# A product-key layer whose first query product is taken from the unnormed stream, with root and shift applied to its sums

## The diff under test

The product of query piece 0 no longer reads h. It reads the stream with the gain on it, `x * amp`, in a high part (ScalarE, Copy with a scale) and a low part (VectorE), written chunk by chunk while the output projection still runs. Two more columns carry the shift's high and low parts, so that the product also gives `W^T shift`. VectorE adds up the squares, TensorE sums them over the partitions in one matmul in the middle of the product, and VectorE then multiplies the sums of the product by the root and adds the shift's product. Keys are multiplied for one tile of tokens at a time. h, its parts and `h_nat` are now made behind that: VectorE scales the 8 chunks ahead of the search, ScalarE writes h and its high part behind the scores of the first head, VectorE makes the low parts behind the first eight experts, and the high part of weight piece 25 (the piece of queries 1) comes behind `h_nat` on ScalarE. The ten matmuls that nothing reads (`unread`) are dropped, and VectorE no longer writes chunks 2, 4 and 6 of h.

```diff
             def peer():                                   # TensorE
                 m, E = A[2], sig[2, "ffn", "tensor"]
-                mean_square("f2", E, m["sq"], DC)
-                unread("f2", E, 10, 7)
+                def raw_queries():
+                    ps = [bank(f"raw_q:{j}", RAW_AT + j) for j in range(2)]
...
+                    for c in range(DC):
...
+                        if c == 6:
+                            mean_of_sum("f2", E, bank("ms:f2", MEAN_AT), m["sq"][:, 0, :])
+                        pe.wait_ge(*at(f"raw_high:{c}"))
+                        product(w_high, m["raw_high"], c, T + 2)
+                        pe.wait_ge(*at(f"raw_low:{c}"))
+                        mm = product(w_high, m["raw_low"], c, T)
+                        if c % 4 == 3:
+                            mm.then_inc(split[2].read, 1)
+                        mm = product(w_low, m["raw_high"], c, T + 2)
+                    mm.then_inc(*used.up("raw_q"))
...
                 def queries(i):
-                    columns_of_parts(2, "peer_q", i, h_high, m["h_low"], None if i else "f2", 4 + 2 * (i % 2))
+                    if i == 1:
+                        pe.wait_ge(*at("parts:f2:7"))
+                    columns_of_parts(2, "peer_q", i, h_high, m["h_low"], None, 4 + 2 * (i % 2))
...
-                queries(0)
-                turned_rows_of_h(0)
+                raw_queries()
                 pe.wait_ge(keys_in, 16)
-                keyed(0, 5)
-                for i in range(1, 4):
+                for t in range(TT):
+                    keyed_first(t)
+                for i in range(4):
                     turned_rows_of_h(i)
                 for i in (1, 2):
                     queries(i)
...
+            def residual_raw(V, m, gate):                  # VectorE, in place of residual
+                sq = m["sq"]
+                for i in range(4):
+                    ve.wait_ge(*at(f"out2:{i}"))
+                    ps = bank_of(f"out2:{i}")
+                    for j in range(2):
...
+                        ve.scalar_tensor_tensor(xT[:, c, :], ps[:, j * T:(j + 1) * T], gate[:, c:c + 1], xT[:, c, :],
+                                                ALU.mult, ALU.add).then_inc(*V.up(*names))
+                    if i == 1:
+                        for c in range(4):
+                            raw_low(V, m, c)
+                        ve.wait_ge(*at("sq:f2:3"))
+                        tt(V, sq[:, 0:2, :], sq[:, 0:2, :], sq[:, 2:4, :], ALU.add)
+                    if i == 2:
+                        lows(FRONT + 24, 2)
+                        for c in (4, 5):
+                            raw_low(V, m, c)
...
+                for c in (6, 7):
+                    raw_low(V, m, c)
+                for c in (6, 7):
+                    ve.wait_ge(*at(f"sq:f2:{c}"))
+                    wait_own(V)
+                    tt(V, sq[:, 0, :], sq[:, 0, :], sq[:, c, :], ALU.add, *(["sum:f2"] if c == 7 else []))
...
             def peer():                                    # VectorE
-                scaled_parts("f2", V, m, xT[:, :, :], m["sq"], m["h_low"])
-                lows(FRONT + 25, 2)
...
+                def first_queries():
...
+                    ve.wait_ge(*at("raw_q"))
+                    ve.tensor_reduce(bias, raw[:, :, T:T + 2], AX_X, ALU.add).then_inc(*V.up())
+                    ve.wait_ge(*at("rs:f2"))
+                    for t in range(TT):
+                        o = slice(t * P, (t + 1) * P)
+                        dst = m["pqT"][:, 0:2, o]
+                        tt(V, dst, raw[:, :, o], m["rs"][:, o].unsqueeze(1).to_broadcast([P, 2, P]), ALU.mult, ...)
+                        wait_own(V)
+                        tt(V, dst, dst, bias.unsqueeze(2).to_broadcast([P, 2, P]), ALU.add, f"pq_sb:0:{t}")
+                def scaled_f2(first, last):
+                    for c in range(first, last):
+                        tt(V, m["sq"][:, c, :], xT[:, c, :], m["rs"], ALU.mult, f"scaled:f2:{c}")
+                def parts_of_f2():
+                    for c in range(DC):
+                        low_parts("f2", V, hT, h_high, m["h_low"], c, "high:f2")
+                    lows(FRONT + 25, 2)
...
                     experts(0, 8, 8, ["expert:0:half"], 1)
+                    parts_of_f2()
                     low_half(2 * FRONT + 52, 2)
                     low_half(2 * FRONT + 53, 2)
...
+                first_queries()
+                scaled_f2(0, DC)
                 searched_first()
                 searched(1, first_beside)
...
             def peer():                                    # ScalarE
-                squares("f2", A_, xT, m["sq"], 4, "x_mixed2:{}".format)
-                highs(FRONT + 24, 2)
-                squares("f2", A_, xT, m["sq"], DC, "x_mixed2:{}".format, 2)
-                highs(FRONT + 25, 2)
+                def raw_high(c):
+                    act(A_, m["raw_high"][:, c, 0:T], xT[:, c, :], ACT.Copy, f"raw_high:{c}", scale=amps[2][:, 1, c:c + 1])
...
+                for i in range(4):
+                    for c in (2 * i, 2 * i + 1):
+                        sc.wait_ge(*at(f"x_mixed2:{i}" if c % 2 else f"x_first2:{i}"))
+                        raw_high(c)
+                    for c in (2 * i, 2 * i + 1):
+                        square_of(c)
+                    if i == 1:
+                        highs(FRONT + 24, 2)
                 root("f2", A_, m)
-                shifted_parts("f2", A_, m["sq"], amps[2][:, 1, :], mod_cols(2, 3), "gains:mod2")
...
-                queries(0)
-                rows_of_h(0)
                 scores_of_keys(0)
-                for i in range(1, 4):
+                shifted_parts("f2", A_, m["sq"], amps[2][:, 1, :], mod_cols(2, 3), "gains:mod2")
+                for i in range(4):
                     rows_of_h(i)
+                highs(FRONT + 25, 2)
                 highs(FRONT + 26, 2)
                 queries(1)
                 scores_of_keys(1)
```

More of the change, by code:

```diff
@@ L67 @@
 DIAGS = 4
-WHOLE_BY_VECTOR = (2, 4, 6)
+RAW_AT, MEAN_AT = 0, 7
 BY_VECTOR = 12
@@ L676, in plan @@
                 m["y_nat"] = hT[:, :, :].rearrange("p (t a) n -> p t (a n)", t=TT)
+                wide = DC * (T + 2)
+                m["raw_high"] = work_head[:, m["scratch"]:m["scratch"] + wide].rearrange("p (c n) -> p c n", c=DC)
+                m["raw_low"] = work_head[:, m["scratch"] + wide:m["scratch"] + wide + DC * T] \
+                    .rearrange("p (c n) -> p c n", c=DC)
+                m["query_bias"] = m["shares"][:, 0:2]
             if stage == 3:
@@ L1621, in peer, with product @@
                 m, E = A[2], sig[2, "ffn", "tensor"]
-                mean_square("f2", E, m["sq"], DC)
-                unread("f2", E, 10, 7)
+                def raw_queries():
+                    ps = [bank(f"raw_q:{j}", RAW_AT + j) for j in range(2)]
+                    k, begun = split[2].k("peer_q"), set()
+                    def product(w, x, c, n):
+                        for j in range(2):
+                            at0 = c % 4 * 256 + j * P
+                            mm = pe.matmul(ps[j][:, 0:n], w[:, at0:at0 + P], x[:, c, 0:n], start=(j not in begun),
+                                           stop=True, skip_group_check=True)
+                            begun.add(j)
+                        return mm
+                    for c in range(DC):
+                        q = split[2].turn_of(k, c // 4)
+                        w_high, w_low = high_halves[:, q % HIGHS, :], split[2].at(ring_parts, q)
+                        if c % 4 == 0:
+                            pe.wait_ge(split[2].low, q + 1)
+                        if c == 6:
[8 more added lines that the diff above has]
+                    mm.then_inc(*used.up("raw_q"))
                 def turned_rows_of_h(i):
@@ L1629, in turned_rows_of_h @@
                         t, c = i // 2, 4 * (i % 2) + j
+                        if i < 2:
+                            pe.wait_ge(*at(f"h:f2:{c}"))
                         mm = pe.transpose(ps[:, j * P:(j + 1) * P], hT[:, c, t * P:(t + 1) * P], ident[:, :])
@@ L1645, in keyed, with keyed_first @@
                     mm.then_inc(*E.up(f"ps:{i}"))
+                def keyed_first(t):
+                    ps = bank(f"ps:0:{t}", 5 - t)
+                    pe.wait_ge(*at(f"pq_sb:0:{t}"))
+                    for j in range(2):
+                        mm = pe.matmul(ps[:, j * P:(j + 1) * P], m["pqT"][:, j, t * P:(t + 1) * P], m["keys"][:, j, :],
+                                       start=(j == 0), stop=True, skip_group_check=True)
+                    mm.then_inc(*E.up(f"ps:0:{t}"))
                 def values_of(g):
@@ L1994, in scaled_parts @@
                 ve.wait_ge(*at(f"rs:{tag}"))
-                if tag == "f2":
-                    ve.wait_ge(*at("gains:mod2"))
                 for c in range(DC + 2):
@@ L2001, in scaled_parts @@
                         tt(V, sq[:, c, :], src[:, c, :], m["rs"], ALU.mult, f"scaled:{tag}:{c}")
```

(65 more changed lines are left out.)

## The computation

```python
def _rmsnorm(x, g):                      # the norm, as both blocks use it
    return x * rsqrt(mean(x * x, -1) + 1e-6) * g

h = _rmsnorm(x, g_ffn[l]) * (1.0 + sc_f) + sh_f
x = x + gt_f * _peer(h, w_peer_q[l], peer_sub_keys[l], peer_u[l], peer_v[l])

def _peer(h, w_q, sub_keys, u_tab, v_tab):
    q = (xt @ w_q).reshape(n, PEER_HEADS, 2, PEER_QDIM // 2)       # xt is h, n = 256 tokens
    s = jnp.einsum('nhpd,phkd->nhpk', q, sub_keys)                 # 128 keys a half
    s1, i1 = lax.top_k(s[:, :, 0], K)                              # K = 16
    s2, i2 = lax.top_k(s[:, :, 1], K)
    comb = s1[..., :, None] + s2[..., None, :]
    top_s, pos = lax.top_k(comb.reshape(n, PEER_HEADS, K * K), K)  # -> experts
    gate = jax.nn.softmax(top_s, axis=-1)
    a = jax.nn.gelu(jnp.einsum('nd,nhkd->nhk', xt, u_tab[experts]))
    return jnp.einsum('nhk,nhkd->nd', gate * a, v_tab[experts])
```

## Baseline

| what | value |
|---|---|
| time, median of 3 executions | 2552.57 us (2550.93 to 2556.01) |
| profiled execution: span | 2550.8 us |
| TensorE / VectorE / ScalarE / GpSimd busy | 92% / 51% / 38% / 11% |
| DMA moved | 885.08 MB, mean 347 GB/s |
| last matmul of the mixer's output projection ends | 1545.4 us |
| first addend of h is scaled by the root (VectorE) | 1549.83 us |
| query piece 0 multiplied | 1551.63 to 1558.2 us |
| table of keys: DMA issued, time to landing | 1546.60 us, 7.5 us |
| query pieces 1 and 2 multiplied | 1561.13 to 1567.1 us, 1568.70 to 1574.7 us |

### Its profile

The page is one execution under the profiler, slowest core; times in us unless marked ns, Lnnn a source line. Parts: engine busy times, 40 slices in busy tenths (PEclk is TensorE's granted clock), DMA queues, the critical chain, the costliest instruction groups (busy, mean ns, idle before and its releaser), DMA issues.

```text
span 2550.8 us, 41793 instructions
## 1 busy us (share of the span) xinstructions
PE 2346.9 (92%) x15831; PEld 1529.0 (60%) x15832; DVE 1299.6 (51%) x3184; ACT 973.7 (38%) x2128; POOL 287.0 (11%) x283
## 2 busy tenths in 40 slices
PE   7999989999999999999999999998788777899998
PEld 5679955555555555555477798552222322398997
DVE  2678632222222222222256667776666665567785
ACT  3454321222211111111144455554344444456774
POOL 0000000000000000000000002444444444100000
PEclk9999999999999999999999999999999999999999
DMA  7758799999999999999967557999999999833553
GB/s 299 291 218 318 291 409 416 428 428 428 428 428 429 428 400 376 429 429 428 421 227 313 209 206 291 420 421 421 421 422 421 421 421 422 350 136 138 178 185 133
DMA packets 94202, 885.08 MB, mean 347 GB/s; under 512 B 10480, under 2 KB 10480, under 8 KB 11376
## 3 DMA queue, kind: packets, MB, share of 16 engines
q1 hardware_dynamic: 54144, 594.57, 57.6%
q0 software_dynamic: 39920, 288.65, 27.4%
HBM read 882.13 MB, written 1.05 MB: 346 GB/s over the span
## 4 chain that ended last, share of the span: by engine, by line
PE 58%; DMA 30%; DVE 5%; ACT 4%; issue 2%; POOL 1%; SPq 0%; ACTq 0%; DVEq 0%; POOLq 0%
PE psum L896 16%; DMA weight_ring<-in_moe_pairs 14%; DMA work<-in_uv,work 13%; PE psum L1193 10%; PE psum L1205 7%; PE psum L1652 7%; PE psum L1746 2%; DMA weight_ring<-in_stream 2%; PE psum L919 2%; PE psum L1147 2%; PE psum L1168 1%; ACT work L3126 1%; PE psum L745 1%; DVE work L2758 1%; DMA work<-in_moe_pairs 1%
## 5 line engine op out<-in xcount | busy, mean ns | idle before, releaser
L1652 PE MATMUL psum<-work 128*128 128x512 f32 x1024 | 499.9, 621 | 114.5 <-ACT work L3618 114.4
L1652 PEld LDWEIGHTS psum<-work 128*128 128x128 f32 x1024 | 180.6, 192 | 424.6 <-ACT work L3618 274.9
L2758 DVE CUSTOM_DVE_ANT_0 work<-work 128x1024 f32<-128x1024 f32 x256 | 313.4, 1224 | 212.6 <-DMA work<-in_uv,work 212.2
L2386 DVE TENSOR_TENSOR work<-psum,work 128x256 f32<-128x256 f32 x132 | 56.1, 425 | 676.4 <-PE psum L1179 676.4
L1193 PE MATMUL psum<-work 128*64 128x256 f32 x3168 | 365.2, 383 | 22.0 <-DMA work<-in_moe_pairs 17.3
L1962 DVE TENSOR_TENSOR ring_parts<-weight_ring,peer_parts 128x1024 fp32r<-128x1024 f32 x226 | 270.5, 1221 | 133.8 <-ACT peer_parts L3194 109.3
L3818 POOL DMA_INDIRECT work<-in_uv,work x256 | 274.5, 1072 | 377.1 <-PE psum L1652 340.2
L1193 PEld LDWEIGHTS psum<-work 128*64 128x64 f32 x3168 | 224.8, 137 | 153.1 <-issue 41.2
L3194 ACT ACTIVATE peer_parts<-weight_ring 128x1024 fp32r<-128x1024 f32 x225 | 231.3, 1053 | 217.2 <-DMA weight_ring<-in_stream 123.0
L1205 PE MATMUL psum<-weight_ring,work 128*64 128x512 f32 x1056 | 244.2, 599 | 15.4 <-DMA weight_ring<-in_moe_pairs 9.3
L3356 ACT ACTIVATE work<-psum 128x256 f32<-128x256 f32 x132 | 50.5, 383 | 331.2 <-PE psum L1193 331.2
(11 more groups left out here) (384 smaller groups left out, 3172.9 us busy)
## 6 DMA issues: line engine op xcount, KB each, us to landing
work<-in_moe_pairs SPq DMA_DIRECT2D x96, 2048.0 KB, 23.4
weight_ring<-in_stream SPq DMA_DIRECT2D x182, 1024.0 KB, 5.0
weight_ring<-in_moe_pairs SPq DMA_DIRECT2D x64, 2048.0 KB, 23.8
chunkbuf<-in_moe_pairs SPq DMA_DIRECT2D x32, 2048.0 KB, 22.4
work<-in_by_vector POOLq DMA_DIRECT2D x12, 1024.0 KB, 8.8
work<-in_uv,work POOLq DMA_INDIRECT x256, 22.6
work<-in_rows POOLq DMA_DIRECT2D x1, 1248.0 KB, 14.0
xT<-in_x POOLq DMA_DIRECT2D x1, 1024.0 KB, 12.2
```

Source lines behind the costliest of these rows:

```text
L1652: mm = pe.matmul(psum[:, 2 * t + h, :], m["diag"][:, g % DIAGS, :], m["rows_of_uv"][row_place[g]][:, D + h * 512:D + (h + 1) * 512], start ...
L2386: ve.tensor_tensor(tb, psum[:, 6, 0:256].rearrange("p (q k) -> p q k", q=4), m["b_gu"][:, slice(b0, b0 + 4) if q is None else bass.ds(b0, ...
L2758: ve.tensor_tensor_reduce(row, row, m["h_nat"][:, t, :], 1.0, 0.0, ALU.mult, ALU.add, m["score"][:, g:g + 1]).then_inc(pick_s, 1)
```

## On the chip

New time over old: 1.0032, so close to no change.

| what | before | changed |
|---|---|---|
| time, median of 9 executions | 2552.02 us | 2558.64 us |
| ratio of the changed kernel to the one before | | 1.0032, 95% interval 1.0023 to 1.0041 |
| profiled execution: its own time, span | 2550.8 us (span) | 2561.20 us, 2559.4 us |
| DMA rate from 1580 to 1640 us | 421 GB/s | 338 GB/s |
| mean granted TensorE clock | 0.992 | 0.987 |

What follows compares the result with a forecast made beforehand. The prediction took the expert layer to be bound by the gathers on the DMA. Its terms, -3.7 - 2.4 + 6 + 1.5 = +1.4 us, led to a stated 2553.5 us, range 2547 to 2560 us.

Steps and rivals of the forecast that it cites:

- What bounds the layer: Expert layer: bound by the gathers, with DMA engines nearly idle before the search, then full at 420 GB/s far into it.
- The gain from an earlier search and gather 0: First search in the expert layer: root, h and shift leave its way, so it starts near 1556.8, 3.7 us earlier.
- The keys: Ahead of the first search: keys, issued behind the residual, land near 1555 us and just don't bind.
- The load of query weights: DMA at the expert layer's start: a ring load moves out of the full stretch, gaining about 2.4 us.
- The loss: Behind the first search: pieces 1, 2 and first value product slip about 6 us each; DMA idles about 6 us.
- 1 or 2 us more at piece 3: Query piece 3, after two value products: its 5.73 us leave the DMA idle again, counted as 1.5 us in the sum.
- A piece was priced at 5.73 us: Query pieces on TensorE: 5.73 us is a piece's price; piece 0 was to run about 6.2 us from 1545.4.
- The way named for a slower end: Pieces 3 to 7: DMA runs dry again at each, 6 us more, 2560 us; a slower result had chance 0.21.
- The sum itself: Whole kernel: -3.7 - 2.4 + 6 + 1.5 = +1.4 us, no change that counts, forecast as 2553.5 us.

## Review

### Why the prediction was wrong

The forecast was 2553.5 us and no change that counts; the measured median was 2558.64 us, 0.32% slower (interval 0.23% to 0.41%), at the upper edge of the range of 2547 to 2560 us. The main cause: TensorE's first product with gathered values came 8.2 us later (42.5 instead of 34.2 us behind the end of the output projection), since h, its transposes and query pieces 1 and 2 now stood behind the first search. The eight places for rows were full and none came free, and the gathers, which bound the layer, lost 11.8 us of transfer time between 1580 and 1640 us (338 instead of 421 GB/s). With h, its parts and the high part of piece 25 put back ahead of the search and the first query product still taken from the unnormed stream, the ratio was 1.0011 (0.9999 to 1.0022), and the DMA ran on without a hole.

- What bounds the layer: the DMA, which the change could only start sooner or leave idle. Right. With the first eight gathers held back by 6.7 us, the changed kernel took 2558.13 us, no more than without that; an earlier start is worth nothing where the gathers run dry behind it.
- The gain from an earlier search and gather 0, 3.7 us: it held as forecast. The search started at 1556.83 us, and gather 0 came at 1558.89 instead of 1562.60 us; from the end of the output projection it is 4.6 us.
- The keys, said to land near 1555 us and just not to bind: they landed at 1554.9 us, and the search didn't wait for them, since VectorE was scaling chunks until 1556.9 us. But TensorE did. It stood idle for 2.52 us, 1.5 us longer than its queries needed, and ScalarE wrote h behind the scores. So the wait lies on the path to the first value, where the prediction had none. No run took it away alone.
- The load of query weights said to move out of the full stretch, 2.4 us: it was issued 6.3 instead of 13.0 us behind the output projection, ahead of the gathers. With gather 0 it made a lead of 4.5 us of transfers by 34 us behind the output projection, where 6.1 us had been counted.
- The loss: this is the step that failed, in size and not in kind. Pieces 1 and 2 and the first value were to slip by about 6 us, and the DMA to stand idle for 6 us and 1 or 2 us more at piece 3, 7.5 us in all. It lost 11.8 us. The slip of piece 1's start was 5.9 us (21.6 instead of 15.7 us), as forecast, but gather 8 slipped by 8.5 us, and 7.5 us instead of 6 were lost by 1594 us. A piece was priced at 5.73 us, the price at a granted clock of 1.00, and piece 1 took 8.36 us. TensorE had waited 2.52 us for the keys, did short transposes that waited for ScalarE, 5.1 of 10 us busy, and its clock was 0.50. Kept busy with matmuls that nothing reads, it stayed at 1.00, the first value came 3.6 us sooner than in the changed kernel's trace (2.0 us sooner than in another trace with the changed kernel's order on TensorE), and the kernel took 2555.69 us, ratio 1.0020 (1.0009 to 1.0032). The section "HAM oscillation — how this bites in real kernels" of the page "TensorE: Matmul & The Clock Gate" of the Trainium skill tells of a matmul kernel whose TensorE falls back to the lower clock while it waits for a DMA between groups of matmuls, and starts each next group at it. The trace here agrees in that piece 1 was started at 0.50, but its waits ahead of piece 1, 2.52 us at most, are shorter than those of that kernel.
- The larger miss lies behind gather 8, where 1 or 2 us had been counted for piece 3: 4.3 us were lost behind 1594 us. One gather doesn't fill the queues of 16 DMA engines again: gather 9 came 2.2 us behind gather 8, gather 10 only 7.2 us behind that, with piece 3 between, and from 1594 to 1602 us the rate was 164 and 354 GB/s. Before, gathers 9 and 10 were also 7.2 us apart, and the rate stayed at 424 GB/s, since gathers 6 and 7 were still in flight when gather 8 came at 1583.90 us (the score of pick 6 waited for its rows until 1589.65 us).
- Not in the prediction at all: 1.2 us in the third block, 0.97 us of them a wait of TensorE for the PSUM bank that VectorE was still reading, since the change took one bank less by turn. With the turn put right, the stretch behind the last value took 326.1 us as before, instead of 327.3 us. That run is one execution, of 2552.58 us, below all nine of the changed kernel; its trace shows the 1.2 us, and whether the median would gain more is open.
- The way named for a slower end, that the DMA runs dry again at each of pieces 3 to 7, wasn't what happened: the rate was 423 GB/s from 1620 to 1640 us, over piece 4, and 421 to 422 GB/s behind that. The time that it gave, 2560 us, was near, by another cause.
- The sum itself: 2552.57 + 1.4 is 2554.0 us, and not 2553.5 us. That changes nothing in the outcome.

Put together, the DMA was 4.5 us ahead at first and then lost 11.8 us, 7.3 us net, of which 6.5 us show at the last value product; the other 0.8 us are not explained. With the 1.2 us of the third block this is +7.7 us between the two traces and +8.2 us by the ratio, against -3.7 - 2.4 + 6 + 1.5 = +1.4 us as forecast. The same count fits every run. The second and third columns are taken over the 94 us behind the end of the output projection:

| kernel | rate, GB/s | transfers behind, us | last value later, us | first value at, us |
|---|---|---|---|---|
| before | 366 | 0 | 0 | 34.2 |
| changed | 333 | 7.4 | 6.5 | 42.5 |
| first eight gathers held back | 339 | 6.0 | 4.9 | 42.4 |
| bank turn put right | 344 | 4.9 | 4.2 | 40.9 |
| both of the next two | 350 | 3.6 | 3.3 | 39.3 |
| TensorE kept busy | 353 | 2.9 | 2.0 | 38.9 |
| high part of piece 25 ahead of the root | 355 | 2.5 | 1.3 | 38.5 |
| h, its parts and the high part of piece 25 ahead of the search | 361 | 1.1 | 0.4 | 37.0 |

The high part of piece 25 is one part of the slip that can be taken back alone: made ahead of the root, where ScalarE had been idle for 2.7 us, it brought the first value 4.0 us sooner than in the changed kernel's trace and the kernel to 2556.44 us (1.0027, 1.0016 to 1.0038), which the times alone don't tell from the changed kernel. In that trace the clock also came back sooner, which differs from trace to trace, so a part of the 4.0 us may be luck. Taken together with the busy TensorE it brought nothing more (2556.88 us): the two gains overlap.

Open: the first query product from the unnormed stream, with h ahead of the search, brought gather 0 at 17.3 us, no sooner than before (17.2 us), and the first value 2.8 us later. The lower clock is most of that, as piece 1 took 8.3 us there too. So a low clock alone doesn't open the hole: it does where h and what hangs on it have already used up the backlog. Whether some order between the two has an early gather and an early first value wasn't tried.

### What to carry to other kernels

In a layer bound by a stream of transfers into few places, two events count: when the stream starts, and when the first place comes free; a gain at the first is kept only as long as the places last until the second. Here eight places covered a first value 19.7 us behind gather 0, and not one 23.1 us behind it. Price work that is moved behind a wait at the clock that the engine will have after that wait. And count how fast the stream fills again, not only when it starts again. Where buffers are taken by turn, one that is no longer taken shifts all behind it: look for waits far from the change.

### What the runs showed of the hardware

The granted clock of TensorE fell from 1.00 to 0.50 at about 1556.2 us, with no wait longer than 2.52 us ahead of it: that was the wait for the keys, and behind it came 1.16 us of matmuls. From there to 1566.2 us TensorE waited at most 1.05 us at a stretch, for one transpose of about 0.5 us at a time, then 1.72 us ahead of piece 1, and the clock stayed at 0.50 until piece 1 had been running for some microseconds (0.50 in 1566 to 1570, 0.59 in 1570 to 1574, 1.00 in 1574 to 1578 us). With short matmuls that nothing reads in the wait for the keys and between the transposes, 9.7 of 10 us busy, it stayed at 1.00. The two were not told apart.

The moment at which the clock comes back differs with the same order of work: about 5.4, 4.2 and 3.0 us behind the start of piece 1 in three traces, which took 8.36, 7.82 and 7.32 us for it. A single trace can't tell an edit's gain of 1 to 2 us from that.

Eight gathers of 1 MB in flight with one load of query weights among them lasted the DMA engines about 25 us: gather 0 was issued at 1558.89 us and the share first fell in 1582 to 1586 us.
